# A hybrid decoder step: mixer and memory stages in another order, projection weights in three pieces, memory keys inside the sample tile, three memory tiles in flight

### Which function is being tuned?

```
h = x + W_out [ rms(yA) ; rms(yB) ]        # from one projection rms(x) @ w_in, 1792 columns
      yA = u * (tril(W_s) @ layernorm(v) + b_s)   with u, v = gelu of the first 1024 columns
      yB = sliding-window attention, 8 query / 2 key heads, sinks, T5 relative bias
h = h + softmax(q k_mem / sqrt(128)) v_mem @ w_mo # 4 heads, 256 memory rows; q = rms(h) @ w_mq
h = h + PEER(rms(h))                        # 16384 experts, 8 product-key heads, top-16
y = rms_final(h)
```

### Which lines change?

The squares of yA become y_squares and are issued on ACT ahead of qT whenever another tile follows. On PE the transposes of xn move ahead of those of the exponentials, and the gate product behind these; for the sample tile the wout products of the last prompt tile (projected) move ahead of its scores. DVE's copies follow in the same order. win is loaded in three pieces, two of them ahead of the Toeplitz rows; the constants are waited for in two groups; the bias products move between the z products and the key/value products. kTc_s is loaded early. The memory rows are loaded into PT, both tiles at once, before the sample tile's second half; m_square, m_scaled, m_gained, m_transposes, m_products and m_keys are called from within the sample tile and from m_turn. The memory attention runs in 11 written-out steps (t, q, x) = (i - 2, i - 1, i): tile x is transposed, tile q gets queries, scores and softmax, tile t is finished. Two xT tiles alternate, the one in wmk's place.

```diff
@@ a_pe
+        last = isinstance(t, int) and t == LAST
+        first = isinstance(t, int) and t == 0
+        if last:
+            projected(e, t)
...
-                e.wait_ge(sem("s_in"), 16 * 2)
+            if last:
+                e.wait_ge(sem("s_k_in"), 16)
...
+        if n is not None:
+            np_ = width(n)
+            e.wait_ge(sem("a_xn"), n + 1)
+            if known(n, 0):
+                e.wait_ge(sem("const_in"), CONSTS_IN)
+            pe_transposes(xn, banks(0, 2), np_, "a_tx")
...
+            e.wait_ge(sem("a_vln"), t + 1)
+            if first:
+                e.wait_ge(sem("ws_ready"), 2)
+            if n is not None:
+                e.wait_ge(sem("a_xT"), (n + 1) * 2)
+            w = wsSs if last else wsTs
...
             for half_ in range(2):
+                if known(n, 0):
+                    e.wait_ge(sem(f"w_in_{half_}"), 16)
                 c = slice(half_ * 512, half_ * 512 + 512)
...
+            if known(n, 0):
+                bias_pe(e)
+                e.wait_ge(sem("w_in_2"), 16)
@@ a_act
             nc.scalar.activation(ktile[0:np_, :], ps[0:np_, 2, 0:KV], ACT.Copy).then_inc(sem("a_kvsb"), 1)
+            if t is not None:
+                y_squares(e, t, p)
             e.wait_ge(sem("a_qmm"), n + 1)
@@ after the sample tile, PE
+    def m_turn(e):
+
+        m_transposes(e, 0)
+        m_products(e, 0)
         e.wait_ge(sem("a_y_ready"), NT + 1)
         pe_transposes(yA, banks(0, 2), SAMPLE, "a_yt")
+        m_transposes(e, 1)
+        m_keys(e, 0)
         e.wait_ge(sem("a_yT"), (NT + 1) * 2)
         for k in range(2):
             c = slice(k * 512, k * 512 + 512)
+            e.wait_ge(sem("m_kv"), k + 1)
             mm_sum(ps[0:SAMPLE, 2 + k, :], [(yT[:, dc, 0:SAMPLE], wout[:, dc, c]) for dc in range(DC)], "a_out")
...
+        m_products(e, 1)
@@ b_pe, the waits of a step
+        if x is not None:
+            e.wait_ge(sem("b_xn"), x + 1)
+            need(e, "b_xT", x * 2)
+            pe_transposes(xn, banks(0, 2), width(x), "b_tx")
...
+            e.wait_ge(sem("b_p"), t + 1)
             need(e, "b_xmid", t * 2)
...
+            e.wait_ge(sem("b_xT"), (q + 1) * 2)
...
+            e.wait_ge(sem("b_q"), q + 1)
@@ SP
             load(cst[:], consts, "const_in")
+            load(relS[:], rel, "const_in")
             load(gain[:], gains, "const_in")
...
+            load(win[:, :, 0:512], w_in[:, :, 0:512], "w_in_0")
+            load(sink[:], sinks.partition_broadcast(128), "rows_in")
...
+            load(win[:, :, 512:1024], w_in[:, :, 512:1024], "w_in_1")
             sp.wait_ge(sem("toep_sb"), 1)
             load(toep_d, toepS, "toep_moved")
             sp.wait_ge(sem("toep_moved"), 16)
...
-            load(win[:], w_in, "w_in_in")
+            load(win[:, :, 1024:IN_COLS], w_in[:, :, 1024:IN_COLS], "w_in_2")
...
+            load(kTc_s[:], kTc, "s_k_in")
...
+            sp.wait_ge(sem("a_pv"), NT)
+            load(memx(0), mem[0:128, :], "mem_in_0")
+            load(memx(1), mem[128:256, :], "mem_in_1")
+            load(wmk[:], w_mk, "m_w_in")
+            load(wmv[:], w_mv, "m_w_in")
```

More of the change, by code:

```diff
@@ L320, in mm_sum, with projected @@
             i.then_inc(sem(done), 1)
+    def projected(e, t):
+        e.wait_ge(sem("a_yT"), t * 2)
+        e.wait_ge(sem("w_out_in"), 16)
+        e.wait_ge(sem("a_q"), t + 1)
+        pp = width(t - 1) if isinstance(t, int) else 128
+        for half_ in range(2):
+            c = slice(half_ * 512, half_ * 512 + 512)
+            mm_sum(ps[0:pp, 2 + half_, :], [(yT[:, dc, 0:pp], wout[:, dc, c]) for dc in range(DC)], "a_out")
     def a_pe(e, t, n):
@@ L364, in a_pe @@
                         i.then_inc(sem("a_s"), 1)
[L365 to L373, removed]
-        if t is not None:
[L376 to L383, removed]
+        if t is not None and not first and not last:
+            projected(e, t)
+        if n is not None:
[4 more added lines that the diff above has]
+            pe_transposes(xn, banks(0, 2), np_, "a_tx")
+        if t is not None:
             e.wait_ge(sem("a_exp"), (t + 1) * (NH + 1))
-            if isinstance(t, int) and t == LAST:
+            if last:
                 for h in range(NH):
@@ L600, in a_dve @@
                                         ALU.add).then_inc(sem("a_xmid"), 1)
+        if n is not None:
+            e.wait_ge(sem("a_tx"), n + 1)
+            need(e, "a_qmm", n)
+            for k in range(2):
+                gained(xT, banks(0, 2), 0, np_, k * 4, 4).then_inc(sem("a_xT"), 1)
+        if t is not None:
+            e.wait_ge(sem("a_pt"), (t + 1) * 4)
+            if sample:
+                nc.vector.tensor_copy(PTn[:], ps[0:DEC_L, 5, :]).then_inc(sem("a_ptV"), 1)
+            elif first:
+                nc.vector.tensor_copy(PT[:, 0:4, 1, :], ps[:, 4:6, :].rearrange("p a (h k q) -> p (a h) k q", h=2, k=2)[:, :, 1, :]).then_inc(sem("a_ptV"), 1)
+            else:
+                nc.vector.tensor_copy(PT[:, 0:4, :, :].rearrange("p a b c -> p (a b c)"), banks(4, 2)).then_inc(sem("a_ptV"), 1)
+        if n is not None and t is None:
+            bias_dve(e)
+            e.wait_ge(sem("rows_in"), 16 * 4)
         if t is not None:
@@ L612, in a_dve @@
                     i.then_inc(sem("a_yA"), 1)
-            e.wait_ge(sem("a_pt"), (t + 1) * 4)
             if sample:
[L615 to L624, removed]
+                e.wait_ge(sem("a_tx"), NT + 1)
+                m_scaled(e, 0)
         if t is not None:
@@ L829, in b_pe @@
+        if t is not None:
             e.wait_ge(sem("b_oT"), t + 1)
+            if t == 0:
+                e.wait_ge(sem("b_o_in"), 16)
             for k in range(2):
-                mm_sum(ps[0:p, 4 + k, :], [(oTb[:, h, 0:p], wmo[:, h, k * 512:(k + 1) * 512]) for h in range(MH)], "b_out")
-    def b_act(e, t, n):
-        p = width(t)
-        sample = isinstance(t, int) and t == LAST
-        if t is not None:
-            if sample:
+                mm_sum(ps[0:p, 6 + k, :], [(oTb[:, h, 0:p], wmo[:, h, k * 512:(k + 1) * 512]) for h in range(MH)], "b_out")
@@ new lines, in b_square, with b_act @@
+    def b_square(e, m):
+        if m <= LAST:
+            mp = width(m)
+            if m == LAST:
+                e.wait_ge(sem("a_xmid"), (NT + 1) * 2)
+            need(e, "b_rstd", m)
+            nc.scalar.activation(sq[0:mp, :], xres[0:mp, m, :], ACT.Square, accum_out=ssq[0:mp, 0:1]).then_inc(sem("b_xssq"), 1)
+    def b_act(e, t, q, x):
+        if t is not None:
+            p = width(t)
+            e.wait_ge(sem("b_pt"), t + 1)
+            need(e, "b_pv", t)
+            nc.scalar.activation(PTb[:, 2:4, :, 0:p].rearrange("p a b c -> p (a b) c"),
+                                 ps[:, 7, :].rearrange("p (a c) -> p a c", c=128)[:, :, 0:p], ACT.Copy).then_inc(sem("b_ptA"), 1)
+        if q is not None:
+            pq = width(q)
+            e.wait_ge(sem("b_qmm"), q + 1)
+            need(e, "b_s", q)
+            nc.scalar.activation(qTm[:, :, 0:pq], ps[:, 2, :].rearrange("p (c t) -> p c t", c=MH)[:, :, 0:pq], ACT.Copy,
+                                 scale=float(MD) ** -0.5).then_inc(sem("b_q"), 1)
+            if q == LAST:
```

353 lines of the change are left out of this document (178 added, 175 removed).

### What did one profiled run look like?

The page is one execution under the profiler, slowest core; times in us unless marked ns, Lnnn a source line. Parts: engine busy times, 40 slices in busy tenths (PEclk is TensorE's granted clock), DMA queues, the critical chain, the costliest instruction groups (busy, mean ns, idle before and its releaser), DMA issues.

```text
span 4512.2 us, 56756 instructions
## 1 busy us (share of the span) xinstructions
PE 4296.7 (95%) x22358; PEld 3710.3 (82%) x22358; DVE 2386.4 (53%) x4464; ACT 1284.9 (28%) x2696; POOL 404.7 (9%) x260
## 2 busy tenths in 40 slices
PE   6988878879999999999999999899999999999999
PEld 4556536669999999999999999878878878877887
DVE  2323212221179987588887885155555555555554
ACT  1122111111122222566666665211111111111111
POOL 0000000001112222111111111100000000000000
PEclk8888879859999999999999999999999999999999
DMA  4000120001122222343333344465555445554452
GB/s 175 0 0 0 50 125 20 19 26 43 38 78 87 93 92 87 120 156 152 151 151 151 151 157 156 152 184 131 136 133 138 131 131 136 134 137 131 131 136 78
DMA packets 383607, 484.73 MB, mean 107 GB/s; under 512 B 290688, under 2 KB 308616, under 8 KB 380104
## 3 DMA queue, kind: packets, MB, share of 16 engines
q1 hardware_dynamic: 381000, 411.43, 30.2%
q10 hardware_dynamic: 2448, 71.30, 3.7%
HBM read 329.78 MB, written 153.89 MB: 107 GB/s over the span
## 4 chain that ended last, share of the span: by engine, by line
PE 94%; DVE 2%; DMA 2%; ACT 1%; issue 1%; POOL 0%; DVEq 0%; ACTq 0%; SPq 0%; POOLq 0%
PE ps L318 47%; PE ps L976 38%; PE ps L1014 3%; PE ps L361 1%; PE ps L992 1%; PE ps L821 1%; DMA gate_in<-gates 1%; PE ps L783 1%; DMA win<-w_in 0%; PE ps L312 0%; PE ps L826 0%; DVE xT L559 0%; DMA vc_s<-vc 0%; PE ps L397 0%; PE ps L441 0%
## 5 line engine op out<-in xcount | busy, mean ns | idle before, releaser
L976 PE MATMUL ps<-xh,uh 128*128 128x364 f32 (+1 forms) x3456 | 1137.9, 329 | 8.1 <-POOL ul L1137 7.2
L976 PE MATMUL ps<-xl,uh 128*128 128x364 f32 (+1 forms) x3456 | 1137.0, 329 | 0.0
L976 PE MATMUL ps<-xh,ul 128*128 128x364 f32 (+1 forms) x3456 | 1135.8, 329 | 0.0
L318 PE MATMUL ps<-vh,wh 128*128 128x512 f32 (+1 forms) x2304 | 898.3, 390 | 15.0 <-DVE wl L1312 13.9
L318 PE MATMUL ps<-vh,wl 128*128 128x512 f32 (+1 forms) x2304 | 898.1, 390 | 0.0
L318 PE MATMUL ps<-vl,wh 128*128 128x512 f32 (+1 forms) x2304 | 897.0, 389 | 0.0
L1322 DVE TENSOR_TENSOR acc<-acc,ps 128x512 f32<-128x512 f32 (+1 forms) x576 | 393.8, 685 | 710.1 <-PE ps L318 710.1
L976 PEld LDWEIGHTS ps<-xh,uh 128*128 128x128 f32 x3456 | 651.0, 188 | 11.3 <-issue 10.1
L976 PEld LDWEIGHTS ps<-xl,uh 128*128 128x128 f32 x3456 | 650.8, 188 | 0.0
L976 PEld LDWEIGHTS ps<-xh,ul 128*128 128x128 f32 x3456 | 650.0, 188 | 0.0
L318 PEld LDWEIGHTS ps<-vh,wh 128*128 128x128 f32 (+1 forms) x2304 | 419.1, 182 | 120.4 <-issue 14.2
(11 more groups left out here) (214 smaller groups left out, 3826.5 us busy)
## 6 DMA issues: line engine op xcount, KB each, us to landing
hidden_after_gelu<-hid SPq DMA_DIRECT2D x128, 544.0 KB, 3.0
gates<-gs ACTq DMA_DIRECT2D x17, 4096.0 KB, 11.3
act_in<-hidden_after_gelu SPq DMA_DIRECT2D x128, 544.0 KB, 6.0
gate_in<-gates SPq DMA_DIRECT2D x128, 544.0 KB, 7.4
ur<-u_t SPq DMA_DIRECT2D x128, 512.0 KB, 4.4
vr<-v_w SPq DMA_DIRECT2D x128, 512.0 KB, 3.5
ur<-wq SPq DMA_DIRECT2D x16, 512.0 KB, 4.1
win<-w_in SPq DMA_DIRECT2D x1, 7168.0 KB, 22.5
```

The costliest lines, as they stand in the source:

```text
L318: i = nc.tensor.matmul(out, lhsT, rhs, start=(k == 0), stop=(k == len(pairs) - 1))
L976: i = nc.tensor.matmul(ps[:, h_bank(like, k), 0:w], lhsT, rhs, start=(m == 0), stop=(m == len(parts) - 1))
```

### What were the times without the change?

| | |
|---|---|
| time, median of 3 | 4513.93 us (4512.45 to 4514.62) |
| the profiled execution | 4513.97 us, span of its instructions 4512.2 us |
| PE busy | 4296.7 us (95%) |
| DVE, ACT, POOL busy | 2386.4, 1284.9, 404.7 us (53%, 28%, 9%) |
| chain that ended last | PE 94%, DVE 2%, DMA 2%, ACT 1%, issue 1% |
| granted clock of PE, mean | 0.961 of 2.4 GHz |

### What was expected?

TensorE was taken as the bound, through its waits and low-clock time, with gains only in the first 1021 us. Terms 70 + 1 + 20 + 26 + 32 + 20 = 169 us off 4513.97 gave 4345 us, range 4322 to 4386.

### What happened to the run time?

Change in run time: -3.8%.

The changed kernel takes 4340.4 us (median of 4, 4339.49 to 4341.40) against 4514.16 us before, a ratio of 0.9616 with a 95% interval of 0.9599 to 0.9632. The forecast was 4345.

What follows compares the result with a forecast made beforehand.

Steps and rivals of the forecast that it cites:

- Squares of yA: Mixer loop, seven iterations: waits ahead of yA and win go, 61.4 to 51.5 us each; gain 70 us (62 to 79).
- win in pieces: Opening: with win in three pieces ahead of the queue, kv products start at 32 to 34 us; gain 20 (17 to 22).
- Sample tile and memory keys: Stage from 537 to 694.1 us: waits fall from 40.2 to 21 us, busy PE by 7; gain 26 (12 to 36).
- Three tiles: Memory attention, seven tiles: copies hidden behind other tiles' work, steps of 19.7 us; gain 32 us (25 to 39).
- Last tiles: Stage from 871 to 974.4 us: fewer waits, query products behind dense work; gain 20 us (12 to 26).
- clock: Rival, 10%: the two short waits left per mixer iteration still make the clock fall; 26 us lost, 4371 us.
- Pieces: Rival, 8%: win's first pieces or the bias come too late, kv starts as before; 20 us back, 4365.
- no overlap: Rival, 8%: DVE's order delays Pm or the sum, memory steps stay at 25 us; 32 back, 4377.
- slower: Rival, 3%: clock low through whole mixer iterations, up to 98 us each; about 4670 if all seven.

Runs made afterwards that it cites:

- y_back: The changed kernel with the squares of yA moved back behind the copy into kTa on ACT; 4398.8 us.
- xn_behind: The changed kernel with DVE's scaling of xn moved behind the two copies into yT; 4329.0 us.
- two_tiles: The changed kernel with two tiles of the memory attention in flight, the tile transposed also getting queries in the same step; 4370.3 us.
- sample_half: The changed kernel with the last prompt tile's wout products cut in two, before the sample's scores and behind the transposes of STm; 4337.2 us.
- xn_late: The changed kernel with the transposes of xn put behind those of the exponentials, directly ahead of the gate product; 4357.2 us.
- y_alone: The kernel before the change with only the squares of yA moved ahead of qT; 4460.9 us.

### Why was the prediction right, point by point?

*Squares of yA* (70 forecast, 71.4 measured). yT was to be complete 5.8 us after the end of an iteration; the wout products start 143.47 - 137.79 = 5.68 after it. The rest was to take 45.7 and takes 45.5. y_back shows that the price is the wait and the clock behind it, and xn_behind that what I left as bound by "xn ahead of yT" was just that.

*win in pieces* (20, 18.7). z starts at 12.75, the bias products hide behind it, the third piece comes last. It came just ahead of 34.16, at the late end of the forecast; it was issued only at 19.51, behind the 10.3 us of the Toeplitz rows. The other x rows arrived later than the 45 that I had: DVE waits for them until 46.99, and PE for xn 2.49 us at 50.07.

*Sample tile and memory keys* (26, 24.0). 18.6 us of waits for the 21 counted, 5.79 for the exponentials among them (5.8); the square of xres 1 costs 3.43 (4.1). PE's busy time fell by only 2.4 us (116.9 to 114.5) where I had 7: the clock stayed lower than I assumed, 0.77. That the term came so close is in part luck, since fewer waits made up for half of that miss. No run undoes the early loads or the new place of the memory keys, so for these 24 us the cause is read from the waits in the trace and not shown by an experiment.

*Three tiles* (32, 35.0). Steps of 19.5 us for 19.7, and one wait for Pm, 4.17 (4.3), in the first full step, which takes 25.0 us: 5.6 more than the others, where I had 7.3. My 0.8 us a step for the clock was well placed, but from one tile of the kernel before, with query products of 7.41 us, I didn't see why. In three of its seven steps they take 9.04 us behind the same wait. The next tile's products, and the windows of both groups (clock 1.00 and 0.81):

```profile
747.13 9.04 PE L318 MATMUL ps<-xT,wmq 128*128 128x128 f32 x64 [1.91 <-DVE xT L559]
```
```profile
722.35:729.76 7.41, 7.41 (x66) 7.41 (x67) 1.40 (x2) 0.69 (x4) 0.00 (x0) 1.00 0.01 2
747.13:756.17 9.04, 9.04 (x66) 9.04 (x67) 1.40 (x2) 0.69 (x4) 0.00 (x0) 0.81 0.00 0
```

Three times 1.63 us in seven steps are 0.7 a step. two_tiles brings the wait back, and the swing with it; in the changed kernel's full steps from the second on neither is there.

*Last tiles* (20, 23.5). The 5.00 us wait for the sample's Pm is 0.87, for the sum into xres; the query products of 64 columns take 7.26 us instead of 11.92. The waits are 3.5 us (some 3); what came beyond the forecast is busy time, and up to 2 us of it can be the swing of the clock, since the 22.25 us row shown under sample_half takes 24.39 in xn_late with the same order.

Of the rivals, *clock* did not come about in the changed kernel, but its argument against was too strong. I took the 1.64 us wait of the earlier trace rows at a clock of 1.00 as proof that such waits are free; xn_late, y_alone and two_tiles lose 1.6 us of clock behind waits of 1.6 to 2.0 in some iterations and none in others, and so did the memory attention of the kernel before, whose trace I had. The changed kernel has one such wait in an iteration, and its loop loses none. The Trainium skill (TensorE: Matmul & The Clock Gate, A second HAM failure mode: psum-queue depth-cycling) describes, for a bf16 kernel, a clock that swings with small idles between groups of matmuls; the rows of 7.41 and 9.04 us behind one and the same wait agree with it. *Pieces* and *no overlap* are refuted by the opening's and the steps' rows, *slower* by the loop's clock.

### What carries over to other kernels?

Price a stall on TensorE as the wait and the work that then runs at the low clock, and look first for what an engine does ahead of the work that TensorE waits for: the place of two squares on ACT was worth 58 us here, and that of one scaling on DVE, which the change left as it was, another 11. Where a pipeline's remaining waits are short, removing one can be worth more than its length. A load that gates the first product is worth cutting, and worth issuing before a round trip through memory; here either alone, with the other moves of the opening kept, did 11.9 and 8.4 us of 18.7.

### What did the runs show of the hardware?

The same 64 products behind the same wait of 1.98 us took 7.41 us in some steps and 9.04 in others of one execution; behind 4.42 us the low clock came in each iteration that I read. The kernel before shows the same two times, 7.41 and 9.04 us, behind 1.91. What decides between them stays open. The 12 KB of Toeplitz rows on SP's queue took 1.4 us with no piece of win ahead, 10.3 behind two pieces of 2 MB and 15.8 behind 7 MB.
